# Phase borders by token groups, four weight slots, and sums of squares added by GpSimd

**Profile.** The page is one execution under the profiler, slowest core; times in us unless marked ns, Lnnn a source line. Parts: engine busy times, 40 slices in busy tenths (PEclk is TensorE's granted clock), DMA queues, the critical chain, the costliest instruction groups (busy, mean ns, idle before and its releaser), DMA issues. The chain is left out here.

```text
span 3732.7 us, 49419 instructions
## 1 busy us (share of the span) xinstructions
PE 3382.5 (91%) x19579; PEld 3292.2 (88%) x19579; DVE 1904.4 (51%) x2395; ACT 793.5 (21%) x1513; POOL 990.9 (27%) x435
## 2 busy tenths in 40 slices
PE   8799998987989999999987988888698999999995
PEld 8788888986989999999987877777697999999995
DVE  1333332222275666566566233434337776777775
ACT  1433332112141111111112332333214111111110
POOL 1112111112223333333330211111122434434430
PEclk8899999988999999999998988989899999999997
DMA  4111111122312111111222001101231111111112
GB/s 164 41 47 55 57 57 57 54 70 94 107 69 71 59 56 56 67 67 59 75 85 79 33 26 39 41 25 41 81 113 41 40 45 39 39 45 39 40 38 102
DMA packets 86089, 225.58 MB, mean 60 GB/s; under 512 B 8000, under 2 KB 45120, under 8 KB 85872
## 3 DMA queue, kind: packets, MB, share of 16 engines
q1 hardware_dynamic: 44064, 163.16, 12.5%
q10 hardware_dynamic: 41936, 61.17, 4.7%
HBM read 193.89 MB, written 30.41 MB: 60 GB/s over the span
## 5 line engine op out<-in xcount | busy, mean ns | idle before, releaser
L717 PE MATMUL bank<-xh,wh 128*128 128x384 f32 x3888 | 1356.5, 349 | 83.0 <-DVE xl L2098 35.1
L717 PE MATMUL bank<-xl,wh 128*128 128x384 f32 x3888 | 1330.3, 342 | 0.0
L717 PE MATMUL bank<-xh,wl 128*128 128x384 f32 x3888 | 1328.3, 342 | 0.0
L698 POOL TENSOR_TENSOR wh<-raw,ones 128x1024 fp32r<-128x1024 f32 x206 | 421.5, 2046 | 2637.2 <-PE bank L717 1600.3
L717 PEld LDWEIGHTS bank<-xh,wh 128*128 128x128 f32 x3888 | 756.3, 195 | 112.3 <-issue 79.4
L717 PEld LDWEIGHTS bank<-xl,wh 128*128 128x128 f32 x3888 | 756.0, 194 | 0.5
L717 PEld LDWEIGHTS bank<-xh,wl 128*128 128x128 f32 x3888 | 753.2, 194 | 0.0
L2119 DVE SCALAR_TENSOR_TENSOR cc<-pad,cw,cc 128x1024 f32<-128x1024 f32 x352 | 633.1, 1798 | 7.6
L700 POOL TENSOR_TENSOR wl<-raw,wh 128x1024 fp32r<-128x1024 f32 x206 | 564.3, 2739 | 16.2
L717 PE MATMUL bank<-hh,wh 128*128 128x384 f32 x1056 | 364.6, 345 | 42.7 <-DVE hl L2129 27.8
L717 PE MATMUL bank<-hl,wh 128*128 128x384 f32 x1056 | 360.6, 342 | 0.0
(11 more groups left out here) (232 smaller groups left out, 2717.5 us busy)
## 6 DMA issues: line engine op xcount, KB each, us to landing
raw<-in_w SPq DMA_DIRECT2D x206, 512.0 KB, 3.3
ada_w<-in_ada SPq DMA_DIRECT2D x80, 512.0 KB, 3.4
residual_scratch<-y ACTq DMA_DIRECT2D x9, 1536.0 KB, 5.6
xg<-residual_scratch ACTq DMA_DIRECT2D x9, 1536.0 KB, 7.8
xr<-mixer_scratch ACTq DMA_DIRECT2D x16, 576.0 KB, 3.8
front<-in_ada SPq DMA_DIRECT2D x16, 512.0 KB, 7.3
y<-in_x SPq DMA_DIRECT2D x1, 4608.0 KB, 19.1
mixer_scratch<-hout ACTq DMA_DIRECT2D x24, 192.0 KB, 1.9
```

Source lines behind the costliest of these rows:

```text
L698: nc.gpsimd.tensor_tensor(wh[s][:, :], raw[s][:, :], ones[:, 0:1].broadcast_to([128, 1024]), ALU.mult).then_inc(w_hi[s], 1)
L717: return nc.tensor.matmul(out, lhsT, rhs, start=start, stop=stop)
```

**Starting point.**

| | before |
|---|---|
| median of 3 runs | 3732.8 us (3732.07 to 3733.01) |
| profiled execution, own time | 3734.57 us |
| its span | 3732.7 us |
| TensorE busy | 3382.5 us, 91% |
| VectorE busy | 1904.4 us, 51% |
| GpSimd busy | 990.9 us, 27% |
| ScalarE busy | 793.5 us, 21% |
| TensorE matmuls | 19,579 |
| mean granted clock | 0.938 of full speed |

**Task.**

```python
def trunk_layer(x, mod, l, p, init, rows):
    shift1, scale1, gate1, shift2, scale2, gate2 = jnp.split(mod[:, None, :], 6, axis=-1)
    xn = rmsnorm(x, p['norm_mix_pre'][l]) * (1.0 + scale1) + shift1
    y, new = even_mixer(...) if l % 2 == 0 else odd_mixer(...)   # in and out projections, scans
    x = x + gate1 * rmsnorm(y, p['norm_mix_post'][l])
    xn = rmsnorm(x, p['norm_ffn_pre'][l]) * (1.0 + scale2) + shift2
    y = conv_ffn(xn, ...)       # (gelu(dwconv(a)) * v) @ w_out,  a, v = split(xn @ w_in), 2 x 2816 features
    return x + gate2 * rmsnorm(y, p['norm_ffn_post'][l]), new
```

**Change tried.** There are four slots for split weights instead of two. The last four blocks of an output projection and the first four of the next phase go group by group (`by_groups`). Their norms' steps stand between the matmuls of a unit (one block, one group, 24 matmuls). The sums of squares: ScalarE squares, GpSimd adds tiles, and three matmuls with a column of ones sum over partitions. A pair of the FFN projects two blocks ahead of the down projection of the pair before, the last pair all four; the FFN loops have four turns of two pairs. GpSimd also clears the pads and y. The loop over the odd heads is unrolled. PSUM banks, tiles and counts of semaphores change along with it.

The core of the diff:

```diff
+SLOTS = 4
-        wh = [sb(f"wh{s}", [128, 1024], f32r) for s in range(2)]
+        wh = [sb(f"wh{s}", [128, 1024], f32r) for s in range(SLOTS)]
...
 # GpSimd
+            def add_square(g, last):
+                q = done["units"] % 2
+                done["units"] += 1
+                pool.wait_ge(sq_full, made.next(sq_full))
+                link(nc.gpsimd.tensor_tensor(ssq[:, tg(g)], ssq[:, tg(g)], sq[q], ALU.add), sq_free)
+                if last:
+                    nc.gpsimd.memset(tickp[:, :], 0.0).then_inc(group_summed, 1)
+            def tree(g):
+                pool.wait_ge(half_squared, made.next(half_squared, 2))
+                for w in (4, 2, 1):
+                    link(nc.gpsimd.tensor_tensor(xt[:, 0:w, tg(g)], xt[:, 0:w, tg(g)], xt[:, w:2 * w, tg(g)], ALU.add),
+                         tree_ready if w == 1 else pool_order)
+            def out_sums(stores, normed):
...
+                for g in range(3):
+                    for b in range(4):
+                        add_square(g, b == 3)
+                        if (g, b) == (1, 2):
+                            tree(0)
+                        if g == 2:
+                            if b == 3:
+                                tree(1)
+                            split()
+                tree(2)
...
+            def ffn_sums(followed):
+                for g in range(3):
+                    for i in range(KT):
+                        pool.wait_ge(sq_full, made.next(sq_full))
+                        if i:
+                            link(nc.gpsimd.tensor_tensor(xt[:, 0, tg(g)], xt[:, 0, tg(g)], xt[:, i, tg(g)], ALU.add))
+                    nc.gpsimd.memset(tickp[:, :], 0.0).then_inc(group_summed, 1)
+                if followed:
+                    tree(0)
+                    split()
+                    split()
+                    tree(1)
+                    tree(2)
 # TensorE
+            def by_groups(between, fresh):
+                slots = [slot() for _ in range(4)]
+                for u in range(12):
+                    g, b = u // 4, u % 4
+                    unit(slots[b], g, u, between.get((g, b), {}), fresh and b == 0)
+            def over_features(norm, squares):
...
+                for c in range(3):
+                    last = mm(mb[TOTAL][:, 4 * norm + c:4 * norm + c + 1], squares[:, c * CH:(c + 1) * CH], ones[:, 0:1])
-            def boundary(last_part, first_part):
-                part, part_ready = last_part
-                part(0)
-                part(1)
-                part_ready(0)
-                gram(0, 0)
-                spread(0)
...
+            def boundary_out(columns):
+                norm_banks_free()
+                project_heads(slot())
+                for _ in range(3):
+                    project_all(slot())
+                by_groups({(1, 0): {4: sum_post(0, ssq)}, (1, 1): {0: scale(0)},
+                           (2, 0): {2: sum_pre(0), 5: scale(2), 7: sum_post(1, ssq)}, (2, 1): {2: scale(1)}}, False)
+                head = {(0, 0): {4: sum_post(2, ssq)}, (0, 1): {0: scale(3), 5: sum_pre(1)}, (0, 2): {0: scale(4)},
+                        (1, 1): {7: sum_pre(2)}, (1, 2): {3: scale(5)}}
...
+                by_groups(head, True)
+            def down_last(followed):
...
+                for c in range(3):
+                    between = ({}, {3: sum_post(0, squares), 4: scale(0)}, {3: sum_post(1, squares)})[c]
...
+                if followed:
+                    sum_pre(0)()
+                scale(1)()
+                if followed:
+                    scale(2)()
+                sum_post(2, squares)()
+                scale(3)()
+            def boundary_odd():
...
+                down_last(True)
+                by_groups({(0, 1): {5: sum_pre(1)}, (0, 2): {0: scale(4)}, (1, 1): {7: sum_pre(2)}, (1, 2): {3: scale(5)},
+                           (2, 1): {KT: lambda: logits(0)}, (2, 2): {KT: lambda: logits(1)}}, True)
...
+                def pair():
+                    block(0)
+                    block(1)
                     down()
-                    for j in range(1, 4):
-                        project_all(slot())
...
+                    block(2)
+                    block(3)
 # ScalarE
+            def half_squares(g, half):
+                act.wait_ge(x_half, n.next(x_half))
+                four = slice(4 * half, 4 * half + 4)
+                fn(xt[:, four, tg(g)], y[:, four, tg(g)], ACT.Square).then_inc(half_squared, 1)
 # VectorE
+            def rest_of_boundary():
+                post_scale(1)
+                lower(0, 0)
+                post_add(1, 0)
+                lower(0, 1)
+                post_add(1, 1)
+                lower(0, 2)
+                lower(0, 3)
...
+            def boundary_end():
...
+                adds(1, 0, 4)
+                inverse_rms(0)
+                post_scale(0)
+                adds(1, 4, 8)
+                post_add(0, 0)
+                post_add(0, 1)
+                adds(2, 0, 4)
+                inverse_rms(1)
+                post_scale(1)
+                adds(2, 4, 8)
...
             def ffn(layer):
...
+                for t in range(2):
+                    conv_taps(t, 0, 12)
+                    value(t)
+                    lower_half(t)
```

More of the change, by code:

```diff
@@ L71 @@
                'ss_ready': 1,
[L72 to L100, removed]
+               'w_used0': 1,
+               'w_used1': 1,
+               'w_used2': 1,
+               'w_used3': 1},
  'act.ret': {'act_order': 6,
@@ new lines @@
+             'w_used1': 1,
+             'w_used2': 1,
+             'w_used3': 1},
+ 'dve.ffn0': {'a_padded': 4,
+              'ada_used': 8,
+              'conv_done': 4,
+              'dve_order': 46,
+              'gelu_done': 4,
+              'h_new': 4,
+              'hh_ready': 4,
+              'hl_ready': 4,
+              'mb_free0': 12,
+              'mb_free1': 12,
+              'mb_free2': 12,
+              'mb_free3': 12,
+              'mb_free4': 2,
+              'mb_full0': 12,
+              'mb_full1': 12,
+              'mb_full2': 12,
+              'mb_full3': 8,
+              'pj_free0': 8,
+              'pj_free1': 8,
+              'pj_free2': 8,
+              'pj_full0': 8,
+              'pj_full1': 8,
+              'w_used0': 3,
+              'w_used1': 3,
+              'w_used2': 3,
+              'w_used3': 3},
@@ new lines @@
+ 'dve.ffn1': {'a_padded': 4,
+              'conv_done': 4,
+              'dve_order': 46,
+              'gelu_done': 4,
+              'h_new': 4,
+              'hh_ready': 4,
+              'hl_ready': 4,
+              'mb_free0': 12,
+              'mb_free1': 12,
+              'mb_free2': 12,
+              'mb_free3': 12,
+              'mb_full0': 12,
+              'mb_full1': 12,
+              'mb_full2': 12,
+              'mb_full3': 8,
+              'pj_free0': 8,
+              'pj_free1': 8,
+              'pj_free2': 8,
+              'pj_full0': 8,
+              'pj_full1': 8,
@@ L286 @@
               'pj_free2': 4,
[L287 to L305, removed]
+              'w_ready0': 1,
+              'w_ready1': 1,
+              'w_ready2': 1,
+              'w_ready3': 1},
  'pe.ret': {'ada_loaded': 64,
@@ L621, in once @@
                         if what == "w":
-                            weights(turn * nw + (n0 + w), (n0 + w) % 2)
+                            weights(turn * nw + (n0 + w), n0 + w)
                             w += 1
@@ L691, in _, with split @@
             nc.gpsimd.memset(tickp[:, :], 0.0).then_inc(consts_made, 1)
-            def split(s):
-                pool.wait_ge(raw_loaded[s], made.next(raw_loaded[s], 16))
-                pool.wait_ge(w_used[s], made.before(w_used[s]))
+            done = {"blocks": 0, "units": 0}
+            def split(at=None):
+                if at is None:
+                    at = done["blocks"]
+                    done["blocks"] += 1
+                s, r = at % SLOTS, at % 2
+                pool.wait_ge(raw_loaded[r], made.next(raw_loaded[r], 16))
+                if at >= SLOTS:
+                    pool.wait_ge(w_used[s], made.before(w_used[s]))
@@ L702, in _, with splits @@
-            split(0)
-            split(1)
-            with made.loop(pool, "pool.split", NBLK // 2 - 1):
-                for s in range(2):
-                    split(s)
+                nc.gpsimd.tensor_tensor(wl[s][:, :], raw[r][:, :], wh[s][:, :].bitcast(f32), ALU.subtract).then_inc(w_ready[s], 1)
+            def splits(turns):
+                first = done["blocks"]
+                with made.loop(pool, "pool.split", turns):
+                    for i in range(SLOTS):
+                        split(first + i)
+                done["blocks"] += SLOTS * turns
@@ L711, in _ @@
+            for n in range(SLOTS):
+                split()
+            splits(8)
+            split()
+            out_sums(256, 6)
+            splits(16)
+            ffn_sums(True)
+            splits(6)
+            split()
```

(326 more changed lines are left out.)

824 lines of the change are left out of this document (370 added, 454 removed), and 17 rows, old and new, of the table PER.

**Outcome.** Change in run time: -0.59%.

| | before | after |
|---|---|---|
| median | 3732.8 us | 3709.0 us (3704.9 to 3714.8, 5 runs) |
| ratio of the runs | | 0.9941, 95% interval 0.9926 to 0.9955 |
| span of the profiled execution | 3732.7 us | 3707.3 us |
| TensorE busy | 3382.5 us | 3309.8 us |
| mean granted clock | 0.938 | 0.927 |

The kernel became faster by 24 us, where 108 were forecast. The first view is the page of the changed kernel: busy time by engine (PEld is TensorE's loading of weights), and the two groups that answer to the earlier trace rows. A tap, the first of them, is one multiply-add of the convolution's filter on VectorE.

What follows compares the result with a forecast made beforehand. TensorE was taken to bound the kernel where the change acts, between phases summing squares or waiting for the norm's chain. From 3732.8 us, 213 could go and about 105 come back: 3625 us, range 3575 to 3672.

Steps and rivals of the forecast that it cites:

- 21 sums of squares at 5.52 us: After output projections and first FFN, and at the end: matmuls of y with itself, 116 us, none hidden, could go.
- waits for rstd: TensorE's waits for the norm's reciprocal between phases: 54 us that could go.
- the entry of the FFN: First pair's taps, 8 x 1.8 us a tile, two tiles in series, end after two covering blocks: 8 us, twice, back.
- The folds: GpSimd folds eight squares in three adds, 7.2 us each; nine before pre-norms, 5 to 6 us exposed each, 50 us back.
- The waits for hl: TensorE's FFN waits, 28 us could go, with two blocks before a down projection; second FFN loop: little over 1 us a turn.
- The strongest way to the other side: GpSimd falls behind at folds, holding back next phase's weights: 25 us a fold, near 3790 us; slower overall given 0.06.
- the adds to y: TensorE's waits on the adds to y: 15 us that could go.
- stops in the last down projections: Two last down projections: VectorE scales and adds residual amid its adds; TensorE waits about 10 us each, 20 us back.
- waits for lowered groups: TensorE waits until the first lowered groups arrive: some 20 us in all come back.

**Why the prediction was wrong.**

The forecast was 3625 us, 3575 to 3672; measured are 3709. The direction was right, and so were the places where something would go or come back. Several sizes were wrong, and two costs were put at nothing.

**The main cause: what TensorE no longer summed, it waited.** The forecast said that 21 sums of squares at 5.52 us, 116 us, stood on the path, "none of it hidden", and added 54 us of waits for rstd, the reciprocal norm that follows each sum, to what could go: 170 us. At the three borders between phases that held 18 of the 21 sums, TensorE's busy time did fall, by 66.5 us, but its idle time rose by 63.3, and the borders gave 3 us.

The old kernel shows why the sums were worth less than their length. With seven eighths of them left out there, 101 us by the forecast's figure, the time fell by 35 us, and the waits for rstd rose from 54.1 to 107.9 us. In proportion I estimate some 40 us for all 21 in the old order (35 x 8/7); some residual adds took 7.6 us longer in that run, so it may be a little more. Behind the sums lies VectorE's own chain: the scale (3.4 us), eight residual adds (4.3), the pre-norm (3.4) and the lowered parts of each group, one after another. A busy TensorE in front of a chain is not the chain. In the old order the sums and the waits for rstd were largely one slack, counted twice.

The new order puts projection between the steps of this chain; how much of the chain that hides was not measured by itself. The changed kernel's trace shows what the two terms became. The old sums took 121.1 us less of TensorE, but the new ones take 22.0 us, which the forecast put at nothing, and the waits for rstd fell by 33 us, from 54.1 to 21.2: 132 us in place of 170.

**The second cause: the entry of the FFN costs about 50 us, not twice 8.** The forecast let two tiles' taps, the convolution's multiply-adds on VectorE, run out behind two covering blocks. With nine of the twelve taps of each of these tiles left out, the time fell by 50 us. Three steps were missed. The first block's last group is now done only three units of projection (12.7 us) before the four blocks that go group by group end, so both tiles' taps begin late. GpSimd refills four slots of split weights in that very time, and the first tile's eight taps took 23.1 us, not the 14.4 that the mean of 1.8 us gave. And the second covering block did not cover: its banks wait for ScalarE, whose program has the second tile's gelu first, so TensorE stood 27.7 us in layer 1; in layer 0 it stood 16.6 us for conditioning columns that VectorE takes after both tiles. With ScalarE's evictions and these columns moved forward, the wait of 16.6 us went and that of 27.7 fell to 9.9, but the ratio to the kernel before moved only from 0.9941 to 0.9920, within the intervals: TensorE then waited for VectorE, 17.0 us for split products and 13.5 for its adds.

**A term put at nothing: the clock.** All matmuls outside the sums, equal in number, took 26.4 us longer than in the kernel before. The next view is of the changed kernel, by stretch: TensorE's block ahead of the wait of 27.7 us and the one behind it (length, busy time and instructions by engine, clock, DMA).

```profile
2848.00:2861.00 13.00, 12.80 (x74) 12.48 (x72) 12.86 (x5) 1.77 (x2) 11.08 (x5) 1.00 0.30 92
2888.50:2903.30 14.80, 14.80 (x72) 14.80 (x73) 10.89 (x10) 1.78 (x5) 0.00 (x0) 0.83 0.00 0
```

Ahead of it the granted clock is 1.00, 2.4 GHz; behind it the mean is 0.83, with matmuls of 0.52 us at 1.2 GHz before those of 0.33. The block took 14.8 us instead of 12.7, so a wait costs more than its length. By the Trainium skill, "TensorE: Matmul & The Clock Gate", "What's actually happening", an idle array falls to the lower of two clock states and activity releases it; this trace agrees.

**What was right, and where by luck.** The folds, GpSimd's sums of eight squared tiles, were put at 50 us exposed; cut from three adds to one, 6.4 to 1.0 us, they gave 54. Four units of projection do not cover scale, residual, squares and fold, as forecast: TensorE waited 35.7 us for nine folds of 6.4, so some 4 us of each were exposed where 5 to 6 were forecast. That the time agrees so well is in part luck: of the 47.6 us between the profiled executions 17.6 are busy time of the same matmuls, at a mean granted clock of 0.932 instead of 0.927, which the forecast did not have. The waits for hl, the low part of a pair's product, all went, 27.8 us. But 22.5 of them were two waits ahead of the last down projections and the ten in the loop of the second FFN 0.5 us each, where the forecast had a little over 1 us a turn. The strongest way to the other side, GpSimd holding back the weights, did not come: 5.5 us of waits for split weights in all.

**The ledger,** from TensorE's busy time and waits in the two profiled executions:

| term | forecast, us | measured, us |
|---|---|---|
| matmuls of the sums | -116 | -99 |
| all other matmuls | 0 | +26 |
| waits for rstd, hl and the adds to y that were to go | -97 | -76 |
| waits for folds | +50 | +36 |
| stops in the last down projections | +20 | +22 |
| waits for lowered groups | +20 | +8 |
| entries of the FFN | +16 | +40 |
| other waits, the remainder | 0 | +18 |
| sum | -107 | -25 |

The forecast's own rounding made it 108. The clock's loss stands in the second line, so the waits cost more than their own lines say: taken out, the folds gave 54 us and the entry 50. With both cut, and one reciprocal moved forward, the changed kernel took 3609.5 us, 101 us less. What the lower clock and the other waits are worth was not timed by itself.

**What to carry to other kernels.**

Before an engine's busy time is counted as gain, follow the chain that runs beside it: what can be gained is the gap in the next engine's timeline, not the length of the work taken away, and a wait that ends on the same chain is not added a second time. When work is interleaved so that a phase ends sooner, look at what the next phase begins with: here the taps that start it became ready later, in the time in which four slots of weights were split. A wait names the engine that came last and not the one behind it: TensorE's 27.7 us named ScalarE, which stood behind VectorE's taps, and moving ScalarE's part forward mostly renamed the wait.

**What was not expected of the hardware.**

A VectorE tap of 1,024 columns took 1.28 us alone and 2.80 to 3.30 us beside GpSimd's splits, and a split's two passes took 2.88 and 3.26 us beside the taps against 1.89 and about 2.4 alone. The two engines took turns: at the entry of layer 1 each slow tap ended 1.08 us after the end of a pass, and each pass 1.76 or 2.25 us after the end of a tap. The Trainium skill, "SBUF — State Buffer", "Who interferes with whom", states that a VectorE instruction with two SBUF inputs contends with a GpSimd one that reads SBUF; the taps have two, and the trace agrees. Holding two of four splits back until the first tile's taps were done only moved the loss: 33.7 us for sixteen taps against 32.0.

Waiting and a lower clock went together, by enough to matter: with the same matmuls, TensorE's busy time was 3309.8 us in the changed kernel at a mean granted clock of 0.927, and 3292.2 at 0.932 with the folds cut.
